# RWKV-7 chunk inverse: both orientations of the inverse by matmul instead of a transpose on VectorE

### Which function is being tuned?

```python
def step(S, inp):
    r_t, w_t, k_t, v_t, kk_t, a_t = inp
    sa = jnp.einsum('bhvk,bhk->bhv', S, kk_t)
    S = (S * w_t[:, :, None, :] - sa[..., None] * (kk_t * a_t)[:, :, None, :]
         + v_t[..., None] * k_t[:, :, None, :])
    return S, jnp.einsum('bhvk,bhk->bhv', S, r_t)

s_fin, y = lax.scan(step, s0.astype(jnp.float32), xs_t)
```

### Which lines change?

A third gram is made in the block's turn: `bp` against `K[:, :, 0]` with the operands exchanged, 32 matmuls of 32 columns into banks 6 and 7. VectorE masks it with `first` to get the start of `X[:, 0]`, and adds the identity to both orientations in one operation, 512 wide; the first transpose goes. In levels 1 to 3 the second product is computed in both orientations, `X1^T PM` and `PM^T X1` (each matmul takes its first operand transposed), into the two halves of bank 5, with the two matmuls of a head and chunk next to each other in program order. One subtraction, 512 wide, then updates both halves of `X`, and the three transposes and the semaphore `x_turned` go. Level 4 makes one orientation as before.

```diff
@@ -481,7 +481,7 @@
                "bonus_out", "bonus_v", "mb", "x0", "mk", "y_inside", "bt_rest", "prod_mv", "mv_out", "rhat", "prod_t", "y_done", "y_out",
                "gn_c", "gn_sq", "gn_var", "gn_root", "o_in", "o_turned", "o_out", "rw_out", "s_eyes", "s_masked", "s_prod", "s_tt", "s_step",
                "s_state", "s_ys", "s_ys_out")
-        several = {"turned": 4, "turned_out": 4, "gram": 2, "x_turned": 3, "prod_p": 4, "p_out": 4, "prod_x": 4, "x_out": 4, "prod_wg": 2, "wg_out": 2,
+        several = {"turned": 4, "turned_out": 4, "gram": 3, "prod_p": 4, "p_out": 4, "prod_x": 4, "x_out": 4, "prod_wg": 2, "wg_out": 2,
                    "tt_out": 4, "step": 4, "state": 4}
         g = {n: self.counter(n) for n in one + tuple(several)}
 
@@ -629,7 +629,10 @@
                             for j in groups(i):
                                 for e in range(2):
                                     to = ps[row(j), bank + e, cols * CH * p:cols * CH * (p + 1)]
-                                    end = mm(to.rearrange("s (a t) -> s a t", a=2), of[rr(e), p, row(j)], K[rr(e), p, :, row(j)], start=True, stop=True)
+                                    if of is None:
+                                        end = mm(to, K[rr(e), p, 0, row(j)], bp[rr(e), p, row(j)], start=True, stop=True)
+                                    else:
+                                        end = mm(to.rearrange("s (a t) -> s a t", a=2), of[rr(e), p, row(j)], K[rr(e), p, :, row(j)], start=True, stop=True)
                         end.then_inc(g["gram"].sem, 1)
 
                     def first_gram(i):
@@ -644,6 +647,8 @@
                         K = kr(i)
                         if i:
                             wait("state", i - 1)
+                        gram(i, 6, None, 1)
+
                         if i:
                             wait("y_out", i - 1)
                         for bank, of in ((0, zb(Z_V, i)), (1, K[:, :, 0, 0:w]), (2, nar(kpe, i)), (3, nar(bpe, i))):
@@ -676,17 +681,14 @@
                                         for j in groups(i):
                                             end = mm(ps[row(j), 2, HD * (PAIRS * e + p):HD * (PAIRS * e + p + 1)], MK[row(j), e, p, 0, :], vt[row(j), 2 * p + e, :], start=True, stop=True)
                                 end.then_inc(g["prod_mv"].sem, 1)
-                            if l > 1:
-                                wait("x_turned", i, l - 1)
                             wait("p_out", i, l)
                             for e in range(2):
                                 for p in range(PAIRS):
                                     for j in groups(i):
-                                        to = ps[row(j), 5, P * e + CH * p:P * e + CH * p + CH]
+                                        at = P * e + CH * p
                                         if l < LEVELS:
-                                            end = mm(to, X[row(j), 1, e, p, :], PM[row(j), e, p, :], start=True, stop=True)
-                                        else:
-                                            end = mm(to, PM[row(j), e, p, :], X[row(j), 1, e, p, :], start=True, stop=True)
+                                            mm(ps[row(j), 5, at:at + CH], X[row(j), 1, e, p, :], PM[row(j), e, p, :], start=True, stop=True)
+                                        end = mm(ps[row(j), 5, 2 * P + at:2 * P + at + CH], PM[row(j), e, p, :], X[row(j), 1, e, p, :], start=True, stop=True)
                             end.then_inc(g["prod_x"].sem, 1)
                             if l == 1:
                                 if i + 1 < N_BLOCKS:
@@ -1105,14 +1107,9 @@
 
                         w = wide(i)
                         wait("prod_x", i, l)
-                        x, turned = (X[0:w, n, :, :, :].rearrange("t e p c -> t (e p c)") for n in range(2))
-                        to = x if l < LEVELS else turned
-                        if l == LEVELS:
-                            wait("x_turned", i)
-                        tt(to, to, ps[0:w, 5, 0:2 * P], ALU.subtract).then_inc(g["x_out"].sem, 1)
-                        if l < LEVELS:
-                            wait("x_out", i, l)
-                            nc.vector.transpose(turned, x).then_inc(g["x_turned"].sem, 1)
+                        both = slice(0, 2) if l < LEVELS else slice(1, 2)
+                        to = X[0:w, both, :, :, :].rearrange("t x e p c -> t (x e p c)")
+                        tt(to, to, ps[0:w, 5, both.start * 2 * P:both.stop * 2 * P], ALU.subtract).then_inc(g["x_out"].sem, 1)
 
                     def turn(i):
                         w = wide(i)
@@ -1132,12 +1129,13 @@
                         tt(MB[0:w, :, :, :, :].rearrange("s e p a t -> s e p (a t)"), grams(4), mask, ALU.mult).then_inc(g["mb"].sem, 1)
                         AT = MB[0:w, :, :, 0, :]
                         wait("mb", i)
-                        link(tt(X[0:w, 1, :, :, :], AT, over("firstT"), ALU.mult))
+                        tt(X[0:w, 1, :, :, :], AT, over("firstT"), ALU.mult)
                         tt(BT[0:w, 0, :, :, :], AT, over("levelT"), ALU.mult)
-                        x, turned = (X[0:w, n, :, :, :].rearrange("s e p c -> s (e p) c") for n in range(2))
-                        link(tt(turned, turned, self.c("eye", slice(0, w)).unsqueeze(1).to_broadcast([w, 2 * PAIRS, CH]), ALU.add))
-                        nc.vector.transpose(x.rearrange("s a c -> s (a c)"), turned.rearrange("s a c -> s (a c)")).then_inc(g["x0"].sem, 1)
                         wait("gram", i, 2)
+                        link(tt(X[0:w, 0, :, :, :], ps[0:w, 6:8, 0:PAIRS * CH].rearrange("s e (p x) -> s e p x", p=PAIRS), over("first"), ALU.mult))
+                        flat = X[0:w, :, :, :, :].rearrange("s x e p c -> s (x e p) c")
+                        tt(flat, flat, self.c("eye", slice(0, w)).unsqueeze(1).to_broadcast([w, 4 * PAIRS, CH]), ALU.add).then_inc(g["x0"].sem, 1)
+                        wait("gram", i, 3)
                         tt(MK[0:w, :, :, :, :].rearrange("s e p a t -> s e p (a t)"), grams(0), mask, ALU.mult).then_inc(g["mk"].sem, 1)
                         wait("x0", i)
                         if more:
```

### What does the profiler show before the change?

One profiled execution on the slowest core, in us unless ns is written; L12 is line 12 of the kernel. 1 busy time (PEld: TensorE's weight loads), 2 busy tenths in 40 slices (PEclk: granted clock), 3 DMA queues, 4 the chain that ended last, 5 costly groups with the idle time before them and its releaser, 6 DMA issues.

```text
span 3102.2 us, 64547 instructions
## 1 busy us (share of the span) xinstructions
PE 2842.1 (92%) x28069; PEld 2535.1 (82%) x28069; DVE 1513.3 (49%) x2648; ACT 971.9 (31%) x1790; POOL 338.3 (11%) x370
## 2 busy tenths in 40 slices
PE   8997888897887879899999999988989999999998
PEld 7997676665565656567999999978889999999997
DVE  3555455453444544214544444676655654445655
ACT  3102334322333443223322222334342232223333
POOL 1122222210000034100000000112111010000000
PEclk9998887767888889899999999999999999999999
DMA  3011000001000067411111111322231731112333
GB/s 127 35 48 38 4 4 4 4 4 53 9 9 1 1 199 224 155 47 55 62 69 68 62 69 68 105 92 102 103 88 66 51 76 62 68 68 96 129 130 138
DMA packets 92763, 216.72 MB, mean 70 GB/s; under 512 B 26881, under 2 KB 49826, under 8 KB 91714
## 3 DMA queue, kind: packets, MB, share of 16 engines
q1 hardware_dynamic: 86338, 193.71, 19.9%
q0 software_dynamic: 6144, 18.88, 1.9%
HBM read 205.11 MB, written 7.45 MB: 69 GB/s over the span
## 4 chain that ended last, share of the span: by engine, by line
PE 48%; DVE 5%; ACT 2%; issue 1%; DMA 1%; POOL 0%; ACTq 0%; DVEq 0%; POOLq 0%
PE ps L222 43%; PE ps L2305 4%; ACT ds_split L2350 2%; DVE ds_split L2497 1%; DMA ds_raw<-w_mlp_dram 1%; DVE ds_y L2509 1%; PE ps L2249 1%; DVE ds_x L2518 1%; ACT ds_rl L2462 1%; DVE ds_rl L2660 1%; PE ps L2239 1%; PE ps L2229 0%; DVE ds_h L2531 0%; DVE ds_wa L2570 0%; DVE ds_y L2666 0%
## 5 line engine op out<-in xcount | busy, mean ns | idle before, releaser
L222 PE MATMUL ps<-ds_u,ds_split 128*128 128x358 f32 (+1 forms) x4608 | 781.9, 330 | 30.8 <-DVE ds_y L2666 14.1
L222 PEld LDWEIGHTS ps<-ds_u,ds_split 128*128 128x128 f32 x4608 | 763.1, 191 | 42.3 <-issue 21.1
L222 PE MATMUL ps<-ds_h,ds_split 128*128 128x358 f32 (+1 forms) x4608 | 774.9, 328 | 9.4 <-DVE ds_y L2666 6.1
L222 PEld LDWEIGHTS ps<-ds_h,ds_split 128*128 128x128 f32 x4608 | 758.1, 189 | 18.6 <-DVE ds_split L2497 11.9
L2350 ACT CAST ds_split<-ds_raw 128x1024 fp32r<-128x1024 f32 x256 | 268.1, 1047 | 590.5 <-PE ps L222 568.3
L2497 DVE TENSOR_TENSOR ds_split<-ds_raw,ds_split 128x1024 fp32r<-128x1024 f32 x256 | 315.2, 1231 | 144.0 <-ACT ds_split L2350 144.0
L2666 DVE TENSOR_TENSOR ds_y<-ds_y,ps 128x358 f32<-128x358 f32 (+1 forms) x336 | 171.8, 524 | 234.2 <-PE ps L222 232.8
L222 PE MATMUL ps<-h,in_split 128*128 128x358 f32 (+1 forms) x1440 | 240.8, 328 | 14.7 <-DVE h L395 14.7
L2462 ACT ACTIVATE ds_rl<-ds_rl 128x358 f32<-128x358 f32 (+1 forms) x192 | 96.5, 503 | 498.2 <-DVE ds_rl L2660 498.2
L222 PEld LDWEIGHTS ps<-h,in_split 128*128 128x128 f32 x1440 | 236.5, 189 | 16.4 <-issue 12.7
L2660 DVE SCALAR_TENSOR_TENSOR ds_rl<-ps,ds_rstd 128x358 f32<-128x358 f32 (+1 forms) x192 | 101.5, 529 | 262.5 <-PE ps L222 255.5
(11 more groups left out here) (356 smaller groups left out, 3238.2 us busy)
## 6 DMA issues: line engine op xcount, KB each, us to landing
ds_raw<-w_mlp_dram SPq DMA_DIRECT2D x256, 512.0 KB, 3.4
sa_C<-pool_dram SPq DMA_DIRECT2D x128, 144.0 KB, 3.0
sa_C<-pool_dram POOLq DMA_DIRECT2D x128, 144.0 KB, 3.0
in_raw<-w_in_dram SPq DMA_DIRECT2D x20, 512.0 KB, 3.5
ds_x<-xc_dram SPq DMA_DIRECT2D x1, 4288.0 KB, 18.0
ds_wout<-w_out_dram SPq DMA_DIRECT2D x8, 512.0 KB, 7.5
z<-xc_dram SPq DMA_DIRECT2D x2, 1432.0 KB, 11.0
y_dram<-ds_x SPq DMA_DIRECT2D x2, 1432.0 KB, 9.7
```

The costliest lines, as they stand in the source:

```text
L222: last = self.nc.tensor.matmul(out, w[:, a, k, m], rhs[:, b, rk, at:at + c], start=(start and n == 0), stop=(stop and n == 2))
```

### What were the times without the change?

| | |
|---|---|
| time, median of 3 runs | 3109.38 us (3104.18 to 3112.31) |
| profiled execution: time, span | 3104.18 us, 3102.2 us |
| PE, PEld busy | 92%, 82% |
| DVE, ACT, POOL busy | 49%, 31%, 11% |
| mean granted TensorE clock | 0.93 |
| PE busy, 290 to 680 us (RWKV blocks) | 324.4 of 390 us |
| DVE busy, the same stretch | 204.6 of 390 us |
| granted TensorE clock, the same stretch | 0.77 |

### What did the forecast say?

TensorE's program order was taken to bound the RWKV stage: products 4.8, gram 0.35, subtraction 0.3, together 5.4 us a block; eight whole blocks and a half one give 46 us, 3109 + 46 = 3155 us, between 3125 and 3195.

### Did it help?

Slower: a run takes 1.4% more time than it did.

The changed kernel took 3155.28 us (median of 4 runs, 3154.39 to 3161.6) against 3109.68 us before on the same chip: a ratio of 1.0144, 95% interval 1.0126 to 1.0163, about 46 us slower. The two profiled executions lie 54 us apart, because that of before was the fastest of its runs and that of the changed kernel was slower than its median.

The account below looks back on a forecast made before the run.

Parts of the forecast that it names:

- TensorE's order decides; the added matmuls lie on the path, all of it: RWKV stage: TensorE's program order decides its serial chain, so the added 46 us are all on the path.
- A pair on the same tile holds the queue for one matmul: Second products, levels 1 to 3: two matmuls of a pair run one behind the other, 1.3 to 2.6 us more a product.
- 1.6 us more a product, 4.8 us a block: Three doubled second products a block: 1.6 us more each, taken between two readings, 4.8 us together.
- two readings of the array: Doubled second product: 32 matmuls spread over four tiles add 0.4 to 0.85 us; pairs holding the queue, 1.3 to 2.6.
- The stream of the columns: Each doubled second product: 32 added matmuls of 32 columns, spread over four tiles, add 0.4 to 0.85 us.
- The gram adds 0.35 us: Start of the inverse in each block: 32 added matmuls of the new gram cost 0.35 us.
- The wider subtraction costs 0.3 us a block, the transposes give nothing back: VectorE: wider subtraction costs 0.3 us where waited for; four removed transposes, 0.45 us each, lie beside the path.
- The rival: Later inversion levels: denser matmuls keep the granted clock up, their 10 us shrink by almost half, about 3110 us; same: 0.05.

### Why the time was forecast rightly and the mechanism wrongly

**The main cause.** The change gives TensorE 128 more small matmuls a block, 512 more instructions with their weight loads, and the kernel pays for these instructions, not for their arithmetic. The kernel before with 96 of those matmuls added, of one column each, took 1.0125 of its time, nearly all of the change's 1.0144; with the columns doubled and no instruction added it took 0.9994. The price has two parts. Issue: an uninterrupted second product went from mostly 1.28 to 2.10 us from ScalarE's copy to VectorE's subtraction, about 22 us over 27 levels. Supply: TensorE stands still for 1 to 2 us with nothing to wait for, at distances of 128 matmul records, 256 instructions. Those idle times of 0.9 us or more went from 16 pieces and 23 us to 30 pieces and 42 us. Where two follow each other, a block of 256 instructions took 3.5 to 3.6 us before and mostly 3.7 to 4.0 us after, although in the stretches looked at it held only 1.6 to 1.8 us of work. In both traces every one of these pieces ends 2.2 to 2.9 us after a packet of the instruction queue has started. Putting the same one-column matmuls into a wait of TensorE removed the issue part, and 23 us (ratio 1.0074) were left.

The Trainium skill, page "Runtime: NRT & Kernel Launch", section "Instruction fetch mechanics", says that an engine's instructions are refilled in blocks of 256 over a DMA queue of its own, and that the crossing of a boundary is mostly hidden. The trace agrees with the block (17 packets more on the instruction queue for 4352 more records). From 290 us to the first scores of the stage behind, 93 packets started before and 110 after, against 16 and 30 idle pieces of 0.9 us or more, so most crossings are hidden here too. Those inside dense runs of 32x32 matmuls are not and cost up to 2.2 us each, because such a run uses 256 instructions up faster than the next ones come.

**"TensorE's order decides; the added matmuls lie on the path, all of it": right.** The stage behind RWKV started 55 us later in the trace, and 42 us of that lie between ScalarE's copy and VectorE's subtraction in levels 1 to 3.

**"A pair on the same tile holds the queue for one matmul": wrong, and this was the step that failed.** It was read from a stretch where matmuls of 64 columns over two tiles went at half the rate of four. Whatever holds there, at 32 columns the order on the tiles is not what limits. With the pairs taken apart the kernel took 1.0128 of before (1.0111 to 1.0146), against 1.0144 (1.0126 to 1.0163) with the pairs, and the product 2.05 us against 2.10. About a tenth of the loss may be the order; the 20 us or more that this step called for are not. What makes the product dearer is the number of instructions: with one column in the added matmuls it took 2.12 us. The Trainium skill, page "TensorE: Matmul & The Clock Gate", section "The mechanism" of the part on packing small matmuls, says that a weight load overlaps a running matmul only in another row group, by which pairs should be dearer too; the 0.05 us is all that these runs show of it.

**"1.6 us more a product, 4.8 us a block": right in size, by luck.** It was the middle of two readings of the array, 0.4 to 0.85 us and 1.3 to 2.6 us. Measured were 41.8 us over 8.5 blocks, 4.9 us a block: 0.82 us a product by issue, and the rest by instructions that came late. The stream of the columns, counted at 0.4 to 0.85 us, does not come on top of the issue: one column in place of 32 changed the product by 0.02 us. With the columns doubled and no instruction added, an uninterrupted product took between 0.02 and 0.85 us more. The second cost was in the trace of before, as idle time called "issue", 30 us in this stage, and the forecast did not price it.

**"The gram adds 0.35 us": too low, as far as it can be told.** Without the third gram the kernel took 1.0114 of before (1.0091 to 1.0136), with it 1.0144, about 9 us or 1 us a block, on intervals that overlap. TensorE's idle time just ahead of or inside that gram is 5.1 us in the trace. The gram stands behind the longest run of small matmuls, the state's steps. A wait of TensorE for ScalarE near it fell from 8.9 to 2.2 us, which may have hidden part of the gram's own time.

**"The wider subtraction costs 0.3 us a block, the transposes give nothing back": no such cost was seen.** VectorE's part of the levels together with doubled columns and no added instruction took 0.9978 of before (0.9962 to 0.9994), doubled columns alone 0.9994 (0.9982 to 1.0006). The intervals overlap, so the sign is open.

**The rival: denser matmuls keep the clock up, which would have cancelled the loss.** In the changed kernel it did not happen: the granted clock of the blocks was 0.77 before (290 to 686 us) and 0.74 after (290 to 740 us). It did happen where the columns of the second products were doubled and no instruction was added: 0.82 (290 to 692 us). There the products took 11 us more, three groups of other matmuls 31.5 us instead of 39.4, and the kernel 0.9994 of before. In the changed kernel the same groups took 41.5 us, so the lower clock cost little in them. Whether TensorE's waiting for instructions is what lowered it was not tested apart.

Open is what sets the 3.5 to 3.7 us of a block. The traces divide it: 2.2 to 2.9 us from a packet's start to TensorE's next instruction, then 1.0 us or more until the next packet starts. No run changed the supply itself, only how much was asked of it.

### What carries over to other kernels?

On TensorE count instructions, not only columns: in a stage of 32x32 matmuls 32 more of them cost 0.8 us each time, with one column or with 32, and late instructions about as much again. 32 more columns in the same matmuls left the kernel's time as it was, but not for nothing: the products took 11 us more, and other matmuls, under a higher granted clock, gave most of that back. That balance may come out differently elsewhere. Look at idle time that the profile calls "issue" and count the records from one piece to the next; if it is always 128 matmul records or a multiple, the stage is short of instructions, and more work per instruction (wider moving operands, fewer and larger tiles) is likely worth more than a better order, and even work placed in a wait is not free. A step that frees another engine is better paid in columns of matmuls that exist anyway than in new ones.

### What was not expected of the hardware?

- 64 records of 32x32 matmuls took 1.09 us with 64 columns in some products, as with 32 (mostly 1.08 us, 0.74 to 1.35), and 1.93 us in others.
- With the levels' columns doubled the granted clock of the blocks rose from 0.77 to 0.82, and the kernel took 0.9994 of before.
- Each idle piece of TensorE of 0.9 us or more ended 2.2 to 2.9 us after a packet on the instruction queue had started, and the next packet started only after that end.
- A product of 128 records took 2.10 us from copy to subtraction with 32 columns in the added half, and 2.12 us with one column.
- TensorE, at a granted clock of 0.93 to 1.00, was busy 1.7 to 1.8 us out of 3.6 to 3.7 us in stretches of 256 instructions, with no engine to wait for.
- 96 one-column matmuls a block, put where TensorE waits anyway, still cost 23 us over 8.5 blocks, 2.7 us a block.
